# VectorE's rotary sum moved to the end of its slot, and the rotary tables scaled in pieces

### What is the reference?

```python
xn = _rms_norm(h, norm_w)
p = jnp.einsum('ntd,de->nte', xn, w_in)
q, k, v, z_a, b, c, hc, z_b, g_a, g_b = jnp.split(p, _split_points(), axis=-1)
q = _rope(_rms_norm(q.reshape(n, t, N_HEADS, HEAD_DIM), q_norm_w), pos)
k = _rope(_rms_norm(k.reshape(n, t, N_KV_HEADS, HEAD_DIM), k_norm_w), pos)
...
def _rope(x, pos):
    ...
    return jnp.concatenate([x1 * cos - x2 * sin, x2 * cos + x1 * sin], axis=-1).astype(x.dtype)
```

### What does the change do?

In VectorE's loop the block of the rotary sum (item t-3) moves from the head of the slot to its end, behind the sum of squares. The key table is scaled in three pieces under a semaphore of its own, the sample and halo blocks first; the query table is scaled when GpSimd comes to item 12. The products with the tables wait for the piece that they read.

```diff
@@ VectorE, for t in range(NQ + 4) @@
+                if 0 <= t - 2 < NQ:
+                    n = t - 2
...
+                    e.wait_ge(s_qn, n + 1)
+                    if kind == "kv":
+                        e.wait_ge(s_tabk, 1 if n < 2 else (2 if u < 8 else 3))
+                    else:
+                        e.wait_ge(s_tabq, 1)
...
+                if t + 1 < NX:
+                    norm_x(t + 1)
+                if 0 <= t - 1 < NQ:
+                    n = t - 1
...
+                    e.tensor_reduce(out=ssq[n % 2][:, 0:nh], in_=heads(sq[n % 2], nh), axis=AX.X,
+                                    op=ALU.add).then_inc(s_ssum, 1)
                 if 0 <= t - 3 < NQ:
                     n = t - 3
...
                         e.tensor_tensor(out=qb[n % 2][:, 0:nh * 64].rearrange("p (h t d) -> p h t d", t=2, d=32),
                                         in0=tC[n % 2][:, 0:nh * 64].rearrange("p (h t d) -> p h t d", t=2, d=32),
                                         in1=swapped(tS[n % 2], nh), op=ALU.add).then_inc(s_rope, 1)
-                if 0 <= t - 2 < NQ:
...
-                    if n == 0:
-                        e.wait_ge(s_tabq, 2)
...
-                if t + 1 < NX:
-                    norm_x(t + 1)
-                if 0 <= t - 1 < NQ:
...
@@ GpSimd @@
-            e.tensor_tensor(out=tabk[:].rearrange("p u c d -> p (u c) d"), in0=tabq[:].rearrange("p u c d -> p (u c) d"),
-                            in1=wkb[:].unsqueeze(1).broadcast_to([128, 2 * NU, 64]), op=ALU.mult).then_inc(s_tabq, 1)
-            e.wait_ge(s_tabq, 1)
-            e.tensor_tensor(out=tabq[:].rearrange("p u c d -> p (u c) d"), in0=tabq[:].rearrange("p u c d -> p (u c) d"),
-                            in1=wqb[:].unsqueeze(1).broadcast_to([128, 2 * NU, 64]), op=ALU.mult).then_inc(s_tabq, 1)
-            e.wait_ge(s_tabq, 2)
+            for i, (u0, u1) in enumerate(((SAMPLE, NU), (0, 8), (8, 16))):
+                e.tensor_tensor(out=tabk[:, u0:u1, :, :].rearrange("p u c d -> p (u c) d"),
+                                in0=tabq[:, u0:u1, :, :].rearrange("p u c d -> p (u c) d"),
+                                in1=wkb[:].unsqueeze(1).broadcast_to([128, 2 * (u1 - u0), 64]),
+                                op=ALU.mult).then_inc(s_tabk, 1)
             for n in range(NQ):
...
+                elif n == 12:
+                    e.wait_ge(s_tabk, 3)
+                    e.tensor_tensor(out=tabq[:].rearrange("p u c d -> p (u c) d"),
+                                    in0=tabq[:].rearrange("p u c d -> p (u c) d"),
+                                    in1=wqb[:].unsqueeze(1).broadcast_to([128, 2 * NU, 64]), op=ALU.mult).then_inc(s_tabq, 1)
...
                 e.wait_ge(s_qn, n + 1)
+                if kind == "kv":
+                    e.wait_ge(s_tabk, 1 if n < 2 else (2 if u < 8 else 3))
+                else:
+                    e.wait_ge(s_tabq, 1)
                 if n >= 2:
                     e.wait_ge(s_rope, n - 1)
```

More of the change, by code:

```diff
@@ L190, in build_program @@
                                                         sem("k_f32"), sem("q_turned"), sem("q_evicted"))
-        s_tabq, s_ones, s_usin = sem("tables_done"), sem("ones_done"), sem("state_copied")
+        s_tabk, s_tabq, s_ones, s_usin = sem("k_tables"), sem("q_tables"), sem("ones_done"), sem("state_copied")
         s_bc, s_bh, s_bb, s_bz = sem("c_mm"), sem("h_mm"), sem("b_mm"), sem("zb_mm")
@@ L577, in vector_program @@
             for t in range(NQ + 4):
+                if 0 <= t - 2 < NQ:
+                    n = t - 2
+                    kind, u = QITEMS[n]
+                    nh, tab = (4, tabk) if kind == "kv" else (8, tabq)
+                    e.wait_ge(s_rt, n + 1)
+                    e.reciprocal(out=rq[n % 2][:, 0:nh], in_=rq[n % 2][:, 0:nh]).then_inc(s_rinv, 1)
+                    e.wait_ge(s_rinv, n + 1)
+                    if n >= 2:
+                        e.wait_ge(s_tS, n - 1)
+                    e.tensor_tensor(out=heads(qn[n % 2], nh), in0=heads(bank(n % 4), nh),
+                                    in1=rq[n % 2][:, 0:nh].unsqueeze(2).broadcast_to([128, nh, 64]),
+                                    op=ALU.mult).then_inc(s_qn, 1)
+                    e.wait_ge(s_qn, n + 1)
[3 more added lines that the diff above has]
+                        e.wait_ge(s_tabq, 1)
+                    if n >= 2:
+                        e.wait_ge(s_rope, n - 1)
+                    e.tensor_tensor(out=heads(tC[n % 2], nh), in0=heads(qn[n % 2], nh),
+                                    in1=tab[:, u, 0, :].unsqueeze(1).broadcast_to([128, nh, 64]),
+                                    op=ALU.mult).then_inc(s_tC, 1)
+                if t + 1 < NX:
+                    norm_x(t + 1)
+                if 0 <= t - 1 < NQ:
+                    n = t - 1
+                    nh = 4 if QITEMS[n][0] == "kv" else 8
+                    e.wait_ge(s_sq, n + 1)
+                    if n >= 2:
+                        e.wait_ge(s_rt, n - 1)
+                    e.tensor_reduce(out=ssq[n % 2][:, 0:nh], in_=heads(sq[n % 2], nh), axis=AX.X,
+                                    op=ALU.add).then_inc(s_ssum, 1)
                 if 0 <= t - 3 < NQ:
```

### What did one profiled run look like?

One profiled execution on the slowest core, in us unless ns is written; L12 is line 12 of the kernel. 1 busy time (PEld: TensorE's weight loads), 2 busy tenths in 40 slices (PEclk: granted clock), 3 DMA queues, 4 the chain that ended last, 5 costly groups with the idle time before them and its releaser, 6 DMA issues.

```text
span 945.2 us, 15647 instructions; the slowest of 8 cores (935.3 to 945.2 us)
## 1 busy us (share of the span) xinstructions
PE 780.3 (83%) x5045; PEld 404.4 (43%) x5112; DVE 497.9 (53%) x900; ACT 302.7 (32%) x567; POOL 136.4 (14%) x146
## 2 busy tenths in 40 slices
PE   1366755565699999999978888868999999999998
PEld 1133322222344444444445555544444444444443
DVE  1367777777455555555537888873332223322333
ACT  3467533323222222222326656551111111112000
POOL 1522354544300000000000000000000000000000
PEclk9789999999799999999999999987999999999999
DMA  7456242900539122311230000042220223200694
GB/s 187 112 150 174 42 68 45 45 7 1 84 45 184 35 45 45 46 18 28 46 52 2 2 1 2 2 80 77 45 39 11 42 45 45 43 4 1 224 312 154
DMA packets 32655, 61.17 MB, mean 65 GB/s; under 512 B 12160, under 2 KB 13056, under 8 KB 32000
## 3 DMA queue, kind: packets, MB, share of 16 engines
q0 software_dynamic: 20304, 26.39, 20.3%
q1 hardware_dynamic: 12272, 33.79, 11.3%
HBM read 76.97 MB, written 13.51 MB: 96 GB/s over the span
## 4 chain that ended last, share of the span: by engine, by line
PE 61%; DVE 11%; issue 9%; POOL 8%; ACT 4%; DMA 4%; DVEq 1%; SPq 1%; ACTq 0%; POOLq 0%
PE p_pair L433 25%; PE p_pair L338 25%; POOL s_tS L819 7%; PE p_pair L446 6%; ACT s_PT L545 3%; DVE s_qn L607 3%; DVE s_onb L742 2%; DMA s_xbuf<-xin 2%; DMA s_stT<-state_t 2%; PE p_pair L412 1%; PE p_pair L403 1%; PE p_pair L365 1%; DVE s_xnb L572 1%; DVE s_rq L603 1%; PE p_pair L314 1%
## 5 line engine op out<-in xcount | busy, mean ns | idle before, releaser
L338 PE MATMUL p_pair<-s_xnT,s_ring 128*128 128x512 bf16 (+2 forms) x1256 | 236.2, 349 | 2.1 <-ACT s_qT L476 0.8
L338 PEld LDWEIGHTS p_pair<-s_xnT,s_ring 128*128 128x128 bf16 x1280 | 116.3, 99 | 121.8 <-issue 1.3
L433 PE MATMUL p_pair<-s_xnT,s_ring 128*128 128x512 bf16 (+1 forms) x616 | 130.0, 350 | 2.6 <-DVE s_qT L708 1.1
L314 PE MATMUL p_pair<-s_wqkv,s_xnT 128*128 128x512 bf16 x402 | 104.2, 401 | 6.8 <-DMA s_wqkv<-w_qkv 5.6
L433 PEld LDWEIGHTS p_pair<-s_xnT,s_ring 128*128 128x128 bf16 x640 | 58.9, 100 | 62.4 <-issue 3.0
L403 PE MATMUL p_pair<-s_xnT,s_wza 128*128 128x256 bf16 (+1 forms) x576 | 66.5, 271 | 20.3 <-DVE s_za L723 15.1
L300 PE MATMUL p_pair<-s_ident,s_qb 128*128 128x128 bf16 x172 | 18.8, 225 | 63.4 <-DVE s_qb L595 62.3
L757 DVE TENSOR_TENSOR s_m<-s_sgb,p_pair 128x512 f32<-128x512 f32 (+1 forms) x40 | 24.3, 608 | 87.9 <-PE p_pair L433 87.3
L545 ACT ACTIVATE s_PT<-p_pair 128x1024 bf16<-128x1024 f32 x66 | 64.1, 1021 | 17.4 <-PE p_pair L365 17.4
L819 POOL TENSOR_TENSOR s_tS<-s_qn,s_tabq 128x512 f32<-128x512 f32 x34 | 59.8, 1757 | 64.8 <-DVE s_qn L607 64.8
L433 PE MATMUL p_pair<-s_obT,s_ring 128*128 128x512 bf16 (+1 forms) x320 | 65.8, 349 | 0.0
(11 more groups left out here) (90 smaller groups left out, 878.0 us busy)
## 6 DMA issues: line engine op xcount, KB each, us to landing
s_xbuf<-xin SPq DMA_DIRECT2D x18, 512.0 KB, 6.5
s_xo<-xin SPq DMA_DIRECT2D x17, 512.0 KB, 6.5
y<-s_xo SPq DMA_DIRECT2D x34, 256.0 KB, 4.2
s_ring<-w_b POOLq DMA_DIRECT2D x32, 256.0 KB, 4.6
s_ring<-w_g POOLq DMA_DIRECT2D x32, 256.0 KB, 4.7
s_wqkv<-w_qkv POOLq DMA_DIRECT2D x6, 512.0 KB, 11.0
s_wza<-w_za POOLq DMA_DIRECT2D x8, 256.0 KB, 9.0
s_wo<-w_o POOLq DMA_DIRECT2D x2, 1024.0 KB, 11.5
```

Source lines behind the costliest of these rows:

```text
L314: ins = e.matmul(bank(n % 4), lhsT=xnT[:, k, ucol(u)], rhs=wqkv[w][:, k, :], start=(k == 0), stop=(k == 7))
L338: ins = e.matmul(o, lhsT=ring[ch % RING][:, k, :], rhs=xnT[:, k, c0:c0 + width], start=(k == 0), stop=(k == 7))
L433: ins = e.matmul(o, lhsT=ring[ch % RING][:, k, :], rhs=src[:, k, c0:c0 + w], start=(k == 0), stop=(k == 7))
```

### How fast was the old version?

| what | value |
| --- | --- |
| time, median of 3 runs | 948.69 us (947.61 to 950.45) |
| the profiled execution: its own time, its span | 946.44 us, 945.2 us |
| spans of the eight cores | 935.3 to 945.2 us |
| busy PE / DVE / ACT / POOL, share of the span | 83% / 53% / 32% / 14% |
| q/k/v stage in the span, about | 0 to 246 us |
| busy PE / DVE / ACT / POOL from 125 to 150 us | 13.36 / 17.54 / 7.84 / 14.02 us |
| granted TensorE clock, 100 to 200 us, 200 to 225, 225 to 250 | 1.00, 0.93, 0.80 |

### What happened to the run time?

The edit cost 7.7% of the run time.

The changed kernel takes 1022.36 us (median) against 949.11 us, a ratio of 1.0769 (95% interval 1.0743 to 1.0794): 73 us slower. One of the four runs of the changed kernel, in a state in which the cores of one die run at a lower clock, took 1132.44 us; the ratio and its interval are of the other three. The forecast was 972 us, within 953 to 1000 us. The direction held; the size did not.

A forecast was written before the change was run, and what follows sets the result against it. The prediction took a ring between VectorE and GpSimd to bound the stage before, in query slots of 3.90 us. Longer query slots 27, early start -6 and lower clock 3 gave 24 us more: 972 us, range 953 to 1000 us.

The forecast's parts named there:

- the old ring: Query slots before: VectorE's rotary sum waits 0.77 us for GpSimd's sine product, GpSimd 1.58 us for VectorE's heads; change cuts it.
- the new series: Query slots: product, square, sum of squares, rotary sum and transposes in one slot, about 4.7 us; 27 us more over 34 slots.
- The clock: Query slots: TensorE's lower clock of 200 to 250 us costs a few slots some 1.9 us each, about 3 us.
- the upper case: Query slots: a clock that falls for much of them would put the time near 1000 us.
- The early start: Kernel start: VectorE's 10.35 us wait for both tables shrinks to almost nothing; token loads give back part, 6 us gained.
- The key items: Key slots: little to gain or lose, since ScalarE fills them.
- The other side: Query slots: TensorE not held by its order, slots of about 3.2 us, end near 917 us; chance of faster 0.08.

### Why was the prediction right in direction and too small?

The main cause is an order that closes a series, and the clock that falls with it: of the 73 us, some 48 are the clock's. In TensorE's program the transposes of item t-4 stand ahead of the product of item t-1, and they wait for VectorE's rotary sum. With that sum moved behind the sum of squares, the chain rotary sum, transposes, product, square, sum of squares, rotary sum goes around once per slot (one turn of the loop over the items) instead of once in two slots. The order alone, without the table pieces, took 1.0774 of the time before; the whole change took 1.0769. With the product put ahead of the transposes, ScalarE's steps in the same order and everything else of the change kept, the kernel took 937.16 us, 0.9863 of the kernel before.

- **That the old ring is cut, in which VectorE's rotary sum waited for GpSimd's sine product and GpSimd for VectorE: right.** The sine product was 7% of the chain of work that ended last; after, GpSimd has 0% of it.
- **That the new series closes, and its price at full clock: right.** The forecast was 4.7 us per query slot, 0.8 us more than the 3.90 before, 27 us in all. With TensorE kept busy by added products, so that its clock stayed at 1.00, the slots were 4.58 and 4.86 us and the kernel took 974.04 us, 23 us above the 950.92 us measured beside it.
- **The clock: this term failed.** The forecast took "a few slots some 1.9 us each, about 3 us", from the low clock between 200 and 250 us of the kernel before, and gave "near 1000 us" as the upper case. In the changed kernel the granted clock is 0.61 from 125 to 225 us and 0.59 from 225 to 325 us, against 0.98 from 125 to 225 us before. From the third query item on every product, 32 of them, takes 2.96 to 3.62 us instead of 1.89, in series: 48 us together. The added products take 48 us away as well (1022.36 - 974.04). The term was 48 us, not 3, and that is 45 of the 50 us by which the forecast fell short. The price of a slot was near; the number of slots was nearly all, not a few. Even the forecast's own price would have shown more than its upper case: 34 slots at 1.9 us are some 65 us, and 949 + 27 - 6 + 65 = 1035 us. What the forecast missed is that the new series itself lengthens TensorE's wait in each slot, from 1.78 to 2.46 us, so that the old kernel's clock said little about the new one's.
- **The early start, 6 us: won, then lost.** At item 12 the changed kernel was 5.45 us ahead, at item 13 only 0.62. With the tables in pieces alone the kernel took 0.9990 of the time before (0.9973 to 1.0007). The forecast left out what the table scaling does beside VectorE's work: in that run a rotary sum of 0.41 us took 4.94 us, beside a table product of 6.03 us on GpSimd. The Trainium skill, "SBUF — State Buffer", section "Who interferes with whom", says that a VectorE instruction with two SBUF inputs and a GpSimd instruction that reads SBUF shut each other out. The trace agrees: in the changed kernel the slow sum ended at 88.39 us, 0.28 us behind the GpSimd instruction.
- **The key items, put at nothing: some 4 us.** The forecast held that they have little to lose. From the square of item 14 to that of the first query item, four items on, it took 11.64 us before, 15.77 in the changed kernel and 15.73 with the order alone, against 12.81 with the tables alone.
- **The other side, TensorE not held by its order and 917 us: ruled out here.** The order held it. Where the order was turned, the slot was 3.58 us, longer than the 3.2 us assumed, since the rotary sum then overlaps the sine product and takes 1.16 us instead of 0.69.

That TensorE's idle time in this loop lowers its clock is shown by the added products: every step of the series but TensorE's own lasts as long as in the changed kernel, and the clock goes from 0.61 to 1.00. The Trainium skill, "TensorE: Matmul & The Clock Gate", section "What's actually happening", says that the low clock is the default state and that activity releases it; the trace agrees with its two levels (379 and 631 ns for one matmul of the product) and with the direction. The wait ahead of each slot's transposes was 1.78 us before, at a clock of 0.98, 2.46 us after, at 0.61, and 0.95 to 1.23 us with the added products, at 1.00; no run had other amounts of added work. Why the product ahead of the transposes gains no more than it does was not separated further; its slots show the collision of the rotary sum and the sine product, but no run removed it.

### What carries over to other kernels?

Before an instruction is moved within an engine's slot, follow its result through the program order of every other engine back to the same slot: a pipeline that had two slots for a loop may be left with one, although no dependence was added. Where that puts TensorE in series with the others, price its work at both clock levels, since the wait that the series adds can lower the clock and make the series longer still. If so, look first at the order on the waiting engine: here the exchange of two blocks on TensorE, with ScalarE's two to match, turned a loss of 7.7% into a gain of 1.4%.

### What was not expected of the hardware?

- Added work made the kernel faster: seven more matmuls per query item, 1.67 us each time, took the kernel from 1022.36 to 974.04 us.
- A low clock can go with a busier engine. From 125 to 225 us TensorE was busy for 60.05 us at a clock of 0.61 in the changed kernel, and for 55.36 us at 0.98 before: there, more busy time only meant slower matmuls.
- One long GpSimd instruction of 6.03 us stretched a VectorE instruction of 0.41 us to 4.94 us.
